# Opening of a decoder layer kernel: squares on two engines, their sums in PSUM, coefficients on ScalarE

## The chip, the cores and the metric

The kernel runs on all 8 NeuronCores of one Trainium2 chip at once. Its time is the device time of the slowest core in microseconds (us), the median of several executions. The kernel before took 593.79 us (median of 3 runs, 593.2 to 593.86). Of a core's engines five matter here: TensorE (PE in the profile, its weight loads PEld), VectorE (DVE), ScalarE (ACT), GpSimd (POOL), and SyncE (SP), which only issues DMA transfers.

## The reference

One layer of a decoder trunk, on 512 tokens of width 1024 in float32, with shift, scale and gate of every sub-layer computed from a conditioning vector c:

```python
c_act = silu(c)
mod = c_act @ ada_w + ada_b                # 9 x 1024 values: (shift, scale, gate) x 3
sh1, sc1, gt1, ... = split(mod, 9)
h = rms_norm(x, norm_ffn1) * (1 + sc1) + sh1        # rms_norm: x * rsqrt(mean(x*x) + 1e-6) * g
x = x + 0.5 * gt1 * (silu(h @ w_gate) * (h @ w_up)) @ w_down      # d_ff = 2816
x = x + gt2 * mixer(rms_norm(x, ...) * (1 + sc2) + sh2)           # two kinds of attention
x = x + 0.5 * gt3 * swiglu_2(rms_norm(x, ...) * (1 + sc3) + sh3)
y = rms_norm(x, norm_final)
```

The change touches what stands ahead of and at the start of the first gate and up product: the norm of x, the first 2 x 1024 values of `mod`, and the product's first four weight blocks.

## The kernel before

x is held transposed: `xT` has 8 blocks k of 128 channels (partitions) by 512 tokens. A sum over channels is thus a sum over 8 blocks and over partitions; the latter is done by TensorE with a column of ones.

Each product is made in float32 parts: an operand is split into a rounded part (`_hi`) and the rest (`_lo`), and three matmuls (hi x hi, hi x lo, lo x hi) accumulate in PSUM. ScalarE makes the rounded parts by a copy, VectorE the rests by a subtraction.

The opening, engine by engine (all lines are lines of the kernel before):

- **SP** (L380 to L403) issues in this order: small constants and c, the four quarters of x (two blocks k each, 512 KB), the adaLN rows of scale and shift for k = 0, and then in turn the lead weights of block k (512 KB: the k-th rows of the first four weight blocks, `LEAD = 4`) and the adaLN rows for k + 1 (1 MB, three buffers; from k = 3 on it waits for `pro_summed` of the block whose buffer it reuses). After them come the weight blocks from the fifth on.
- **ScalarE** squares the 8 blocks of x (L503 to L507) into two alternating buffers, copies half of the broadcast c out of PSUM, loads its table for the reciprocal root (L512), takes the root (L499), rounds the lead weights of k = 0 (L516), and then for each k rounds h (`norm_hi`, L490) and the lead weights of k + 1.
- **VectorE** adds the squares one by one into `tmpB` (L761), multiplies the adaLN rows of scale by c and sums them (`pro_sum`, L733), makes mean and epsilon (L693), three steps of a Newton iteration on the root (L699 to L701), the second `pro_sum`, then `norm_block` (L721), the rests of the lead weights (L752) and of h (`norm_lo`, L728). For each further k: two `pro_sum`, `norm_block`, `lead_part`, `norm_lo`.
- **GpSimd** adds bias and applies the gain to the scale and shift columns of each k (L423 to L427), and then issues the later adaLN loads.
- **TensorE** broadcasts c (L1156), runs one otherwise useless matmul per block of x (`warm`, L1151, 128 x 256), waits for the last addition of the squares, sums `tmpB` over partitions with 4 matmuls of one column (L1165), 2 warm matmuls, spreads the root's result to all partitions (L1140), 3 warm matmuls, then for k = 0 multiplies all 8 rounded products (L1187), then the 16 others (L1192, L1193), and for k = 1 to 7 waits for `lead_split` and `h_ready` (both rests) before its 24 products (L1122 to L1124). All instructions of an engine run in the order written.

Each matmul of plain float32 (all of L1140, L1151, L1156, L1165) appears in the trace as two weight loads and two matmuls.

## Time and profile before

| | us |
|---|---|
| median of 3 runs | 593.79 |
| the profiled execution, its own time | 593.95 |
| its span on the slowest core (core 1) | 592.1 |
| spans of the other cores | 589.3 to 591.2 |
| TensorE busy on core 1 | 573.3 (97%) |
| VectorE, ScalarE, GpSimd busy | 312.1, 166.9, 73.4 |

The span is the time from a core's first to its last instruction; the execution's time is 1.85 us more. Times inside the trace are counted from the start of the core's span. "Busy" of TensorE is not the same as working at its peak, as matmuls are pipelined and their ends are modelled. A timeline row says: start, duration of the group, engine, line, operation, what is written and read, shape, count, and in brackets how long the engine had been idle and what ended that. Rows are of core 1 unless their group says otherwise.

### The profile page before, as it was taken

The page shows a single profiled execution, that of the slowest core. Times are in us where ns is not written, and L with a number is a line of the kernel's source. Part 1 is how long each engine was busy: PE and PEld are TensorE (multiplying, and loading weights), DVE is VectorE, ACT ScalarE, POOL GpSimd, SP SyncE. Part 2 cuts the span into 40 slices and gives each one's busy share as a digit, 9 for nine tenths or more (in the row PEclk, how much of TensorE's full clock was granted, in tenths as well). Part 3 has the DMA queues.
Part 4 walks back from the last instruction along what each step waited for, and adds up shares of the span by engine and source line. Part 5 has one row for each costly group of instructions (what it writes and reads, how often), then busy time and mean ns, then how long its engine had stood idle before and what let it go on. Part 6 is the DMA issues. An engine that isn't in the chain of part 4 may idle for free.

```text
span 592.1 us, 7372 instructions; the slowest of 8 cores (589.3 to 592.1 us)
## 1 busy us (share of the span) xinstructions
PE 573.3 (97%) x3090; PEld 446.4 (75%) x3090; DVE 312.1 (53%) x466; ACT 166.9 (28%) x205; POOL 73.4 (12%) x115
## 2 busy tenths in 40 slices
PE   6899999999999999999999999999999999999994
PEld 3688888888888888888888889996678869643452
DVE  3998755475566575465635245454235778340111
ACT  4434432142143043034122223224134342120010
POOL 0223010110110111111100000006960000000000
PEclk9999999999999999999999999999999999999999
DMA  8999267757667666766754249489999789999991
GB/s 225 334 324 335 97 190 244 217 183 241 216 201 226 214 219 210 213 224 218 236 172 125 71 127 302 129 251 295 316 331 319 226 270 331 336 342 338 342 334 68
DMA packets 26770, 141.97 MB, mean 240 GB/s; under 512 B 3137, under 2 KB 3521, under 8 KB 16498
## 3 DMA queue, kind: packets, MB, share of 16 engines
q1 hardware_dynamic: 18674, 112.14, 59.4%
q0 software_dynamic: 8064, 29.36, 15.2%
q8 instruction: 24, 0.39, 0.3%
q14 instruction: 8, 0.07, 0.0%
HBM read 141.23 MB, written 0.26 MB: 239 GB/s over the span
## 4 chain that ended last, share of the span: by engine, by line
PE 87%; DMA 7%; DVE 3%; issue 0%; ACT 0%; SPq 0%; POOL 0%; DVEq 0%; ACTq 0%
PE bank L1122 24%; PE bank L1123 24%; PE bank L1124 24%; PE bank L1263 8%; DMA whi<-in_w_stream 6%; PE bank L1275 2%; DMA xT<-in_xt 2%; PE bank L1449 1%; PE bank L1369 1%; DVE h L728 1%; DVE tmpA L721 1%; PE bank L1298 1%; PE bank L1337 1%; PE bank L1348 0%; DVE tmpB L761 0%
## 5 line engine op out<-in xcount | busy, mean ns | idle before, releaser
L1122 PE MATMUL bank<-h,whi_lo 128*128 128x512 f32 (+2 forms) x336 | 127.1, 378 | 0.1
L1123 PE MATMUL bank<-h,whi_lo 128*128 128x512 f32 (+2 forms) x336 | 126.5, 376 | 0.0
L1124 PE MATMUL bank<-h,raw_lo 128*128 128x512 f32 x288 | 112.0, 389 | 0.0
L733 DVE SCALAR_TENSOR_TENSOR ada_ring<-ada_ring,c_row 128x1024 f32<-128x1024 f32 x56 | 68.0, 1223 | 79.2 <-DMA ada_ring<-in_ada_t 79.2
L688 DVE TENSOR_TENSOR raw_lo<-raw,whi_lo 128x2048 fp32r<-128x2048 f32 (+1 forms) x32 | 71.1, 2224 | 51.3 <-ACT whi_lo L483 51.3
L483 ACT ACTIVATE whi_lo<-raw 128x2048 fp32r<-128x2048 f32 (+1 forms) x32 | 59.5, 1860 | 82.7 <-DMA raw<-in_w_stream 79.3
L1122 PE MATMUL bank<-hid,whi_lo 128*128 128x512 f32 (+1 forms) x220 | 76.4, 347 | 0.0
L1123 PE MATMUL bank<-hid,whi_lo 128*128 128x512 f32 (+1 forms) x220 | 76.2, 347 | 0.0
L1124 PE MATMUL bank<-hid,raw_lo 128*128 128x512 f32 (+1 forms) x220 | 76.2, 347 | 0.0
L1122 PEld LDWEIGHTS bank<-h,whi_lo 128*128 128x128 f32 x336 | 63.2, 188 | 12.6 <-issue 1.0
L1123 PEld LDWEIGHTS bank<-h,whi_lo 128*128 128x128 f32 x336 | 63.2, 188 | 11.2
L1124 PEld LDWEIGHTS bank<-h,raw_lo 128*128 128x128 f32 x288 | 54.1, 188 | 11.1
L431 POOL DMA_DIRECT2D ada_ring<-in_ada_t x56 | 29.9, 534 | 216.9 <-DVE ada_ring L733 216.9
L538 ACT ACTIVATE hid<-tmpB 128x512 fp32r<-128x512 f32 x22 | 13.6, 635 | 124.1 <-DVE tmpB L796 124.1
L1122 PEld LDWEIGHTS bank<-hid,whi_lo 128*128 128x128 f32 x220 | 41.7, 189 | 5.2
L1124 PEld LDWEIGHTS bank<-hid,raw_lo 128*128 128x128 f32 x220 | 41.6, 189 | 5.2
L1123 PEld LDWEIGHTS bank<-hid,whi_lo 128*128 128x128 f32 x220 | 41.7, 189 | 5.1
L1122 PE MATMUL bank<-whi_lo,h 128*128 128x256 f32 (+2 forms) x104 | 32.0, 308 | 1.1 <-DVE xT L1000 1.1
L1124 PE MATMUL bank<-whi_lo,h 128*128 128x256 f32 (+2 forms) x104 | 31.1, 299 | 0.0
L1122 PE MATMUL bank<-h,lead_hi 128*128 128x512 f32 x56 | 21.9, 391 | 0.5 <-DVE h L728 0.5
L490 ACT ACTIVATE h<-tmpA,mod 128x256 fp32r<-128x256 f32 (+1 forms) x24 | 13.7, 581 | 30.6 <-DVE tmpA L721 30.6
L1122 PEld LDWEIGHTS bank<-whi_lo,h 128*128 128x128 f32 x104 | 19.7, 189 | 3.1 <-DVE xT L1000 1.4
(287 smaller groups left out, 764.2 us busy)
## 6 DMA issues: line engine op xcount, KB each, us to landing
raw<-in_w_stream SPq DMA_DIRECT2D x41, 1024.0 KB, 7.5
ada_ring<-in_ada_t POOLq DMA_DIRECT2D x56, 512.0 KB, 5.4
rawz<-in_w_stream SPq DMA_DIRECT2D x8, 1024.0 KB, 10.7
rawy<-in_w_stream SPq DMA_DIRECT2D x8, 1024.0 KB, 12.0
ada_pro<-in_ada_t SPq DMA_DIRECT2D x7, 1024.0 KB, 11.5
rawx<-in_w_stream SPq DMA_DIRECT2D x7, 1024.0 KB, 9.0
whi<-in_w_stream SPq DMA_DIRECT2D x5, 1024.0 KB, 20.3
lead<-in_w_stream SPq DMA_DIRECT2D x8, 512.0 KB, 13.6
```

Source lines behind the costliest of these rows:

```text
L431: pool.dma_start(ada_ring[:, s % 2, :], ada_t[(2 * KC + s) * P:(2 * KC + s + 1) * P, :]).then_inc(ada_landed[s % 2], 16)
L483: act.activation(hi_of(n), raw_of(n), ACT.Copy).then_inc(split_hi, 1)
L490: act.activation(h[:, 0, k, t_], tmpA[:, k % 2, t_], ACT.Identity, bias=mod[:, c0:c0 + 1]).then_inc(h_hi_ready, 1)
L538: act.activation(hid1[:, 0, 2 * i + f, :], tmpB[:, f, :], ACT.Copy).then_inc(hid_hi_ready, 1)
L688: dve.tensor_tensor(lo_of(n), raw_of(n), hi_of(n).bitcast(F32), ALU.subtract).then_inc(split_done, 1)
L721: dve.scalar_tensor_tensor(out=tmpA[:, k % 2, t_], in0=xT[:, k, t_], scalar=scale_a[:, r, k:k + 1], in1=m2[:, t_], op0=ALU.mult, op1=ALU.m ...
L733: return dve.scalar_tensor_tensor(out=w_, in0=w_, scalar=1.0, in1=c_row[:, :], op0=ALU.mult, op1=ALU.mult, accum_out=mod[:, at:at + 1])
L1122: pe.matmul(out_, a[0], b[0], start=first, stop=False)
L1123: pe.matmul(out_, a[0], b[1], start=False, stop=False)
L1124: return pe.matmul(out_, a[1], b[0], start=False, stop=last)
L1263: last = pe.matmul(banks[bank][s * OWN:(s + 1) * OWN, 0:w_], src[:, k, :], raw_of(n)[:, c0:c0 + w_], start=k == k_first, stop=k == k_last)
L1275: last = pe.matmul(banks[(0, 5)[h]][s * OWN:(s + 1) * OWN, 0:HALF], src[:, k, :], raw_of(n)[:, c0:c0 + HALF], start=k == 0, stop=k == nk - 1)
```

## The change

The squares of even blocks are made by ScalarE, those of odd blocks by VectorE, into `tmpA` and `tmpB`. No engine adds them: TensorE sums each block's squares over the partitions with 4 matmuls and accumulates over the 8 blocks in PSUM. A warm matmul follows blocks 0 to 4 alone; after the spread there are 5 in place of 3. ScalarE takes the root straight from PSUM, with scale 1/D and an epsilon from a column as bias; the Newton steps and the gain carry the factor D. ScalarE loads its root table ahead of the squares. The coefficients of scale and shift move from GpSimd to ScalarE, one instruction each. Both `pro_sum` of k = 0 now stand behind the Newton steps. The lead weights of k = 0 are rounded after h, in two halves, the first of which frees the first products. For k = 1 to 7 TensorE multiplies the 8 rounded products as soon as the rounded parts are there, then the other 16.

```diff
         @block.gpsimd
-            pool.wait_ge(gain_ready, 2)
-            for k in range(KC):
-                pool.wait_ge(scale_summed, k + 1)
-                pool.tensor_tensor(scale_a[:, 0, k:k + 1], mod[...], cols[...], ALU.add).then_inc(pro_added, 1)
-                pool.wait_ge(pro_added, k + 1)
-                pool.tensor_tensor(scale_a[:, 0, k:k + 1], scale_a[:, 0, k:k + 1], gain_1[:, k:k + 1], ALU.mult).then_inc(scale_ready, 1)
-                pool.wait_ge(pro_summed, k + 1)
-                pool.tensor_tensor(mod[:, k:k + 1], mod[:, k:k + 1], cols[...], ALU.add).then_inc(pro_ready, 1)
+            pool.wait_ge(pro_summed, KC)
...
         @block.scalar
-            for k in range(KC):
-                act.wait_ge(x_landed[k // 2], 16)
-                if k >= 3:
-                    act.wait_ge(sq_used, k - 2)
-                act.activation(tmpA[:, k % 2, :] if k else tmpB[:, 0, :], xT[:, k, :], ACT.Square).then_inc(sq_ready, 1)
+            act.wait_ge(data_landed, 32)
+            act.activation(tail_norm[:, 1, :], ones_ident[:, 0:TB], ACT.Abs_reciprocal_sqrt)
+            for k in range(0, KC, 2):
+                act.wait_ge(x_landed[k // 2], 16)
+                if k >= 4:
+                    act.wait_ge(sq_used, k - 3)
+                act.activation(tmpA[:, k // 2 % 2, :], xT[:, k, :], ACT.Square).then_inc(sq_even, 1)
...
-            root_of(0, first_norm[:, 2, :], first_norm[:, 0, :])
-            lead_part(0)
-            for k in range(KC):
-                act.wait_ge(pro_ready, k + 1)
-                norm_hi(0, k)
-                if k == 0:
-                    act.activation(tmpB[:, 0, :], banks[6][:, :], ACT.Copy).then_inc(rstd_copied, 1)
-                if k + 1 < KC:
-                    lead_part(k + 1)
+            def lead_scale(k):
+                act.wait_ge(scale_summed, k + 1)
+                act.activation(scale_a[:, 0, k:k + 1], mod[...], ACT.Identity, scale=gain_1[:, k:k + 1], bias=cols[...]).then_inc(scale_ready, 1)
+            def lead_shift(k):
+                act.wait_ge(pro_summed, k + 1)
+                act.activation(mod[:, k:k + 1], mod[:, k:k + 1], ACT.Identity, bias=cols[...]).then_inc(pro_ready, 1)
+                act.wait_ge(pro_ready, k + 1)
+            act.wait_ge(gain_ready, 3)
+            act.wait_ge(ss_done, 1)
+            act.activation(first_norm[:, 2, :], banks[7][:, 0:TB], ACT.Abs_reciprocal_sqrt, scale=1.0 / D, bias=eps).then_inc(root_ready, 1)
+            lead_scale(0)
+            lead_shift(0)
+            norm_hi(0, 0)
+            act.wait_ge(lead_landed[0], 16)
+            act.activation(lead_hi[:, 0, 0:T], lead_raw[:, 0, 0:T], ACT.Copy).then_inc(lead_first, 1)
+            act.activation(lead_hi[:, 0, T:D], lead_raw[:, 0, T:D], ACT.Copy).then_inc(lead_rounded, 1)
+            act.activation(tmpB[:, 0, :], banks[6][:, :], ACT.Copy).then_inc(rstd_copied, 1)
+            for k in range(1, KC):
+                lead_scale(k)
+                act.wait_ge(lead_landed[k], 16)
+                act.activation(lead_hi[:, k, :], lead_raw[:, k, :], ACT.Copy).then_inc(lead_rounded, 1)
+                lead_shift(k)
+                norm_hi(0, k)
...
         @block.vector
-            for k in range(1, KC):
-                dve.wait_ge(sq_ready, k + 1)
-                if k >= 2:
-                    dve.wait_ge(sq_used, k - 1)
-                dve.tensor_tensor(tmpB[:, 0, :], tmpB[:, 0, :], tmpA[:, k % 2, :], ALU.add).then_inc(sq_used, 1)
+            for k in range(1, KC, 2):
+                dve.wait_ge(x_landed[k // 2], 16)
+                if k >= 4:
+                    dve.wait_ge(sq_used, k - 3)
+                dve.tensor_tensor(tmpB[:, k // 2 % 2, :], xT[:, k, :], xT[:, k, :], ALU.mult).then_inc(sq_odd, 1)
...
+            dve.wait_ge(root_ready, 1)
+            root, work = first_norm[:, 2, :], first_norm[:, 3, :]
+            step(dve.tensor_tensor(work, root, root, ALU.mult))
+            step(dve.scalar_tensor_tensor(out=work, in0=banks[7][:, 0:TB], scalar=D * EPS, in1=work, op0=ALU.add, op1=ALU.mult))
+            dve.scalar_tensor_tensor(out=first_norm[:, 1, :], in0=work, scalar=-3.0 * D, in1=root, op0=ALU.add, op1=ALU.mult).then_inc(rstd_ready, 1)
             dve.wait_ge(c_copied, 1)
             pro_sum(0, 1)
-            variance(0, first_norm[:, 0, :], banks[7][:, 0:TB])
-            rstd_m2(0, *(first_norm[:, j, :] for j in (1, 2, 3, 0)), ready=rstd_ready)
             pro_sum(0, 0)
             dve.wait_ge(scale_ready, 1)
             dve.wait_ge(rstd_spread, 1)
             norm_block(0, 0, banks[6][:, :])
+            norm_lo(h1, 0, 0)
             lead_part(0)
-            norm_lo(h1, 0, 0)
...
         @block.tensor
-            for k in range(KC - 1):
-                pe.wait_ge(x_landed[k // 2], 16)
-                pe.wait_ge(sq_ready, k + 1)
-                warm(k, 1)
-            pe.wait_ge(x_landed[KC // 2 - 1], 16)
-            pe.wait_ge(sq_used, KC - 1)
-            for b in range(TB):
-                last = pe.matmul(banks[7][:, b:b + 1], tmpB[:, 0, b * P:(b + 1) * P], ones[:, 0:1], start=True, stop=True)
-            last.then_inc(ss_done, 1)
+            for k in range(KC):
+                pe.wait_ge(sq_odd if k % 2 else sq_even, k // 2 + 1)
+                src = (tmpB if k % 2 else tmpA)[:, k // 2 % 2, :]
+                for b in range(TB):
+                    last = pe.matmul(banks[7][:, b:b + 1], src[:, b * P:(b + 1) * P], ones[:, 0:1], start=k == 0 and b == 0, stop=k == KC - 1 and b == TB - 1)
+                if k < KC - 1:
+                    last.then_inc(sq_used, 1)
+                else:
+                    last.then_inc(ss_done, 1)
+                if k < KC - 3:
+                    pe.wait_ge(x_landed[k // 2], 16)
+                    warm(k, 1)
             warm(0, 2)
             pe.wait_ge(rstd_ready, 1)
             spread_blocks(6, first_norm, range(TB))
-            warm(4, 3)
+            warm(4, 5)
...
-            pe.wait_ge(lead_rounded, 1)
+            pe.wait_ge(lead_first, 1)
             pe.wait_ge(h_hi_ready, 1)
             for n in range(LEAD):
+                if n == 2:
+                    pe.wait_ge(lead_rounded, 1)
...
             for k in range(1, KC):
+                pe.wait_ge(lead_rounded, k + 1)
+                pe.wait_ge(h_hi_ready, k + 1)
+                for n in range(LEAD):
+                    for f in range(2):
+                        pe.matmul(gate_up_bank(n, f), w(n, k * 256 + f * P, P)[0], h1[:, 0, k, :], start=False, stop=False)
                 pe.wait_ge(lead_split, k + 1)
                 pe.wait_ge(h_ready, k + 1)
                 for n in range(LEAD):
-                    last = gate_up(n, k)
+                    for f in range(2):
+                        pe.matmul(gate_up_bank(n, f), w(n, k * 256 + f * P, P)[0], h1[:, 1, k, :], start=False, stop=False)
+                        last = pe.matmul(gate_up_bank(n, f), w(n, k * 256 + f * P, P)[1], h1[:, 0, k, :], start=False, stop=k == KC - 1)
```

## Rows read from the trace of the kernel before

**Rows 1.** The page: engines busy; then the chain that ended last, by engine.
```profile
PE 573.3 (97%) x3090; PEld 446.4 (75%) x3090; DVE 312.1 (53%) x466; ACT 166.9 (28%) x205; POOL 73.4 (12%) x115
PE 87%; DMA 7%; DVE 3%; issue 0%; ACT 0%; SPq 0%; POOL 0%; DVEq 0%; ACTq 0%
```

**Rows 2.** Stretches: length, busy us (count) per engine, granted clock, DMA share, GB/s.
```profile
27.30:60.00 32.70, 32.70 (x144) 27.08 (x145) 29.78 (x43) 13.47 (x14) 9.87 (x20) 1.00 0.99 331
60.00:460.00 400.00, 399.94 (x2105) 332.91 (x2104) 212.59 (x298) 113.84 (x125) 61.33 (x85) 1.00 0.68 214
```

**Rows 3.** Timeline of the squares, their additions and the sums over partitions.
```profile
8.12 0.63 ACT L507 ACTIVATE tmpB<-xT 128x512 f32<-128x512 f32 x1 [4.24 <-DMA xT<-in_xt]
...
12.68 3.08 DVE L761 TENSOR_TENSOR tmpB<-tmpB,tmpA 128x512 f32<-128x512 f32 x4 [0.56 <-ACT tmpA L507]
...
14.26 0.63 ACT L507 ACTIVATE tmpA<-xT 128x512 f32<-128x512 f32 x1 [0.16 <-DVE tmpB L761]
...
15.87 0.97 PEld L1165 LDWEIGHTS bank<-ones_ident,tmpB 128*128 128x128 f32 x8 [1.37 <-issue]
15.90 1.02 PE L1165 MATMUL bank<-ones_ident,tmpB 128*128 128x1 f32 x8 [0.99 <-DVE tmpB L761]
```

**Rows 4.** Timeline of TensorE alone, warm matmuls early and late; their first weight loads.
```profile
9.88 2.77 PE L1151 MATMUL bank<-xT 128*128 128x256 f32 x6
...
19.07 1.46 PE L1151 MATMUL bank<-xT 128*128 128x256 f32 x6
...
8.86 0.50 PEld L1151 LDWEIGHTS bank<-xT 128*128 128x128 f32 x2 [1.68 <-DMA xT<-in_xt]
```

**Rows 5.** Lines L1151 and L1165: duration min/median/max in ns.
```profile
L1151 PEld LDWEIGHTS bank<-xT x24: 186/190/337, 8.9 to 19.9; 128*128 128x128 f32 x24
L1165 PE MATMUL bank<-ones_ident,tmpB x8: 242/250/250, 15.9 to 16.7; 128*128 128x1 f32 x8
```

**Rows 6.** Core 3: stretches as in Rows 2, and its spread on the timeline.
```profile
14.00:17.40 3.40, 2.55 (x15) 1.87 (x14) 2.82 (x6) 2.26 (x5) 0.38 (x2) 1.00 0.91 304
17.40:20.80 3.40, 3.38 (x13) 2.74 (x12) 2.23 (x7) 1.06 (x1) 0.19 (x1) 0.50 1.00 347
...
17.88 1.78 PEld L1140 LDWEIGHTS bank<-ones_ident,first_norm 128*128 128x128 f32 x8 [0.58 <-DVE first_norm L701]
17.88 2.08 PE L1140 MATMUL bank<-ones_ident,first_norm 128*128 128x128 f32 x8
```

**Rows 7.** Timeline from the root to the first product.
```profile
17.16 0.21 ACT L499 ACTIVATE first_norm<-first_norm 128x4 f32<-128x4 f32 x1 [0.75 <-DVE first_norm L693]
...
17.86 0.16 DVE L701 SCALAR_TENSOR_TENSOR first_norm<-first_norm 128x4 f32<-128x4 f32 x1
...
18.14 1.06 ACT L516 ACTIVATE lead_hi<-lead 128x1024 fp32r<-128x1024 f32 x1 [0.78 <-DMA lead<-in_w_stream]
...
19.20 0.38 SPq L387 DMA_DIRECT2D ada_pro<-in_ada_t  x1
...
19.35 0.75 DVE L721 SCALAR_TENSOR_TENSOR tmpA<-xT,scale_a,bank 128x512 f32<-128x512 f32 x1 [0.18 <-PE bank L1140]
...
20.19 0.72 ACT L490 ACTIVATE h<-tmpA,mod 128x512 fp32r<-128x512 f32 x1 [0.99 <-DVE tmpA L721]
20.82 0.58 ACT L524 ACTIVATE tmpB<-bank 128x512 f32<-128x512 f32 x1
...
21.06 2.09 PE L1187 MATMUL bank<-h,lead_hi 128*128 128x512 f32 x8 [0.53 <-ACT h L490]
```

**Rows 8.** Timeline of block k = 1, from its adaLN sums to its first product.
```profile
21.81 1.22 DVE L733 SCALAR_TENSOR_TENSOR ada_pro<-ada_pro,c_row 128x1024 f32<-128x1024 f32 x1
...
24.61 0.75 DVE L721 SCALAR_TENSOR_TENSOR tmpA<-xT,scale_a,tmpB 128x512 f32<-128x512 f32 x1 [0.42 <-POOL scale_a L425]
...
27.07 1.22 DVE L733 SCALAR_TENSOR_TENSOR ada_pro<-ada_pro,c_row 128x1024 f32<-128x1024 f32 x1
...
27.30 0.47 PE L1122 MATMUL bank<-h,lead_hi 128*128 128x512 f32 x1 [0.53 <-DVE h L728]
```

More of the change, by code:

```diff
@@ L123, in build @@
         first_norm = sb("first_norm", [P, 4, TB])
-        sb("x_room", [P, X_ROOM])
+        eps = sb("x_room", [P, X_ROOM])[:, 0:1]
         xT, x_lo = twice("xT", [P, KC, T])
@@ L226, in build @@
         cact_ready, c_spread, c_copied, q_zero = sem("cact_ready"), sem("c_spread"), sem("c_copied"), sem("q_zero")
-        sq_ready, sq_used, ss_done, var_ready, ln_ready, root_ready = (
-            sem("sq_ready"), sem("sq_used"), sem("ss_done"), sem("var_ready"), sem("ln_ready"), sem("root_ready"))
+        sq_ready, sq_even, sq_odd, sq_used, ss_done, var_ready, root_ready = (
+            sem("sq_ready"), sem("sq_even"), sem("sq_odd"), sem("sq_used"), sem("ss_done"), sem("var_ready"), sem("root_ready"))
         pro_summed, ada_used, mod_ready = sem("pro_summed"), sem("ada_used"), sem("mod_ready")
@@ L497, in root_of @@
             def root_of(r, dst, var):
-                act.wait_ge(var_ready, r + 1)
+                act.wait_ge(var_ready, r)
                 act.activation(dst, var, ACT.Abs_reciprocal_sqrt).then_inc(root_ready, 1)
@@ L509, in _ @@
                     act.wait_ge(c_spread, 1)
                     act.activation(c_row[:, T:D], banks[5][:, :], ACT.Copy).then_inc(c_copied, 1)
-            act.wait_ge(data_landed, 32)
-            act.activation(tail_norm[:, 1, :], ones_ident[:, 0:TB], ACT.Abs_reciprocal_sqrt)
-            def lead_part(k):
+            def lead_scale(k):
+                act.wait_ge(scale_summed, k + 1)
+                act.activation(scale_a[:, 0, k:k + 1], mod[:, KC + k:KC + k + 1], ACT.Identity, scale=gain_1[:, k:k + 1],
+                               bias=cols[:, C_B + KC + k:C_B + KC + k + 1]).then_inc(scale_ready, 1)
@@ L693, in variance @@
                 dve.tensor_scalar(var, ss, 1.0 / D, EPS, ALU.mult, ALU.add).then_inc(var_ready, 1)
-                dve.wait_ge(var_ready, r + 1)
+                dve.wait_ge(var_ready, r)
             def rstd_m2(r, dst, root, work, var, ready=None):
@@ L754, in _ @@
             dve.wait_ge(data_landed, 32)
-            dve.tensor_scalar(gain_1[:, :], cols[:, C_G:C_G + KC], -0.5, None, ALU.mult).then_inc(gain_ready, 1)
-            dve.tensor_scalar(cols[:, C_B + KC:C_B + 2 * KC], cols[:, C_B + KC:C_B + 2 * KC], 1.0, None, ALU.add).then_inc(gain_ready, 1)
-            for k in range(1, KC):
-                dve.wait_ge(sq_ready, k + 1)
-                if k >= 2:
-                    dve.wait_ge(sq_used, k - 1)
-                dve.tensor_tensor(tmpB[:, 0, :], tmpB[:, 0, :], tmpA[:, k % 2, :], ALU.add).then_inc(sq_used, 1)
+            dve.tensor_scalar(gain_1[:, :], cols[:, C_G:C_G + KC], -0.5 / D, None, ALU.mult).then_inc(gain_ready, 1)
+            dve.tensor_scalar(eps, ones_ident[:, 0:1], EPS, None, ALU.mult).then_inc(gain_ready, 1)
+            dve.wait_ge(gain_ready, 1)
+            lift = cols[:, C_B + KC:C_B + 2 * KC]
+            dve.scalar_tensor_tensor(out=lift, in0=lift, scalar=1.0, in1=gain_1[:, :], op0=ALU.add, op1=ALU.mult).then_inc(gain_ready, 1)
+            for k in range(1, KC, 2):
[3 more added lines that the diff above has]
+                dve.tensor_tensor(tmpB[:, k // 2 % 2, :], xT[:, k, :], xT[:, k, :], ALU.mult).then_inc(sq_odd, 1)
                 if k == 1:
@@ L823, in _ @@
                         if b:
-                            dve.wait_ge(sq_ready, KC + b + 1)
+                            dve.wait_ge(sq_ready, b + 1)
                             if b >= 2:
@@ L856, in tail_add @@
                     n_ = KC - 2 + 2 * e + dd
-                    dve.wait_ge(sq_ready, KC + n_ + 1)
+                    dve.wait_ge(sq_ready, n_ + 1)
                     dve.wait_ge(sq_added, n_ - 1)
@@ L1460, in own_sum @@
             def own_sum(q):
-                pe.wait_ge(sq_ready, 2 * KC + 2 + q)
+                pe.wait_ge(sq_ready, KC + 2 + q)
                 pe.matmul(banks[7][:, 0:OWN], ones, nrm[:, 1, :], start=True, stop=False)
```

7 lines of the change are left out of this document (3 added, 4 removed).

## The prediction

> **What bounds the kernel now.** I read the page's first and fourth parts first. They show TensorE busy for 97% of the span and carrying 87% of the chain that ended last [rows 1]. Then I cut the span into stretches. From 27.30 us to 60 us TensorE is busy without a gap, 144 matmuls in 32.70 us, which is 0.227 us each, and from 60 to 460 it is idle for 0.06 us [rows 2]. So nothing that other engines or DMA do between 27.30 and 460 counts. Behind that, loads take part, but they go into buffers that TensorE frees, so I let a shift of the opening pass to the end in full. The whole question is when TensorE starts the products of block k = 1, at 27.30 in the trace before. The third view is the timeline of the opening. The reader should follow one chain in it: the first quarter of x lands at 8.1; VectorE adds the squares one after the other and ends at 15.76; four one-column matmuls, 8 pairs of weight load and matmul in the trace, run from 15.90 to 16.92 [rows 3]; then come mean, root, Newton steps, spread, `norm_block`, rounding of h, and the first product at 21.06 [rows 7]. From there to 27.30 are 6.24 us for 24 products that at 0.227 need 5.45; the rest is a wait of TensorE for the rests of h and of the lead weights [rows 8].
>
> **The change: sums over partitions on TensorE, the term that decides.** The additions on VectorE go, and with them at most 16.92 − 14.9 = 2 us of the chain (the last square ends at 14.89 [rows 3]). In their place TensorE does 4 one-column matmuls for each of 8 blocks: 32 matmuls, 64 pairs, where there were 8. Each needs its own load of 128 x 128 weights, since the squares are the stationary operand. The weight loads of the old sums come (0.97 − 0.19) / 7 = 0.111 us apart [rows 3, 5], though only one column follows each. So a block costs 8 x 0.111 = 0.89 us at the clock of that moment, and 8 blocks 7.1 us, all on one engine in order.
>
> What the clock is at that moment matters. The warm matmuls run (2.77 − 0.63) / 5 = 0.43 us apart around 10 to 12 us, and (1.46 − 0.38) / 5 = 0.216 apart around 19.5 [rows 4]; 0.63 and 0.38 are the durations of one at either rate. That is the 1.2 and the 2.4 GHz level, whatever the granted clock of a stretch that early says. Before the clock rose TensorE ran 256-column matmuls back to back. In the new order it mostly loads weights. Core 3 says how the chip takes that: from 14.0 to 17.4, where sums and few warm matmuls stood between waits, it kept the clock at 1.00; in the next stretch it was granted 0.50 [rows 6], and its spread has weight loads (1.78 − 0.33) / 7 = 0.21 apart. Core 1, with a little less of sums and more of warm matmuls in that time, did not fall. I therefore expect the lower level all through the new sums.
>
> No row shows a one-column pair at the lower level. From below it is bounded by 0.11, the rate at the upper level; from above by 0.21, core 3's spread, in which 128 columns follow each load. Nearest is the first pair of loads of the first warm matmul, at the lower level: 0.50 − 0.34 = 0.16 apart [rows 4, 5]. I take 0.17. The Trainium skill (TensorE: Matmul & The Clock Gate, section "LDWEIGHTS (loading the stationary operand)") gives a weight load as its columns over 1.2 GHz, 107 ns for 128, so the same at both levels. At the upper one the trace's 0.111 agrees, and by it the sum below would be 3.9 us less, but loads last 337 ns at the lower level against 186 to 190 at the upper, which speaks against it.
>
> The sum, from the first pair at 8.86 (when the first square is done and c is broadcast; the new order changes neither):
> - 64 x 0.17 = 10.9, and 5 warm matmuls of two instructions, 10 x 0.43 = 4.3: the sums are issued by 24.1 and complete at 24.2, where the trace before has 16.92. Squares are never late: ScalarE and VectorE need 4 x 0.6 us each.
> - Root and Newton steps: 17.16 to 18.02 is 0.86 us [rows 7]. The mean's instruction (0.2) goes. The result is there at 25.1.
> - TensorE is by then in `warm(0, 2)`, 4 x 0.43 = 1.7, until 25.8; the spread takes 1.8 and 0.3 to its result: 27.9.
> - VectorE now has both `pro_sum` of k = 0 behind the Newton steps, 2.4 us (21.81 to 24.19 [rows 8]): 27.5. One of them lay beside the sums before. Here the spread hides the second; with the clock up it would not, and the move costs 1.1.
> - `norm_block` at 28.0. From there to the first product were 21.06 − 19.35 = 1.71. Now half of the lead weights (0.58, the time of a 512-column copy) is rounded between; before, all of it (1.06) stood ahead of h [rows 7]. That adds 0.45: 30.15.
> - TensorE stands in the 5 warm matmuls that follow the spread: from 27.5, 10 x 0.43 = 4.3 to 31.8, or 2.2 to 29.7 with the clock up. Since 24.1 it has run without a pause, and I expect the rise within the five. I take 31.1; ends 30.15 and 31.8.
> - 24 products for k = 0: 5.45, if h is ready. VectorE: rest of h, rest of lead weights (waits for the second half, about 30.7) to 31.9, two `pro_sum` to 34.3, `norm_block`, rounding: 36.0. TensorE gets there at 36.55, so no wait; products of k = 1 begin at 36.55 against 27.30.
>
> That is 9.25 us later. The profiled execution took 593.95, of which 592.1 is the span and 1.85 lies around it, so 603.2; the median is 0.16 below the profiled one: 603.0 us.
>
> **The change: what costs or gains nothing.** Rounded products first for k = 1 to 7: same count, same loads; gain only where TensorE waits for a rest, which is once, before k = 1 (0.5 us, within the 6.24 above). GpSimd's two hops become one ScalarE instruction each of some 0.2 (nearest: the root, 0.21). VectorE saves its wait of 0.42 per block [rows 8]; its block then takes about 4.8 in place of 5.2, but TensorE's 5.45 hides either. ScalarE has 1.06 + 0.73 + 0.5 per block, hidden likewise. Queued behind `lead_scale` are the rounding of lead weights and of h; behind TensorE's first wait for sums its whole stream. GpSimd's later loads wait for the last `pro_sum`, as in effect before. SP's load for k = 3 waits for the first `pro_sum` of shift (issued 19.20 [rows 7]), now 27.5; the queue will run dry for a moment. Cover: block 3 is needed by TensorE at 31.1 + 3 x 5.45 = 47.4. If that cover were gone, a late landing would show as a wait at k = 3. The table load moved ahead of the squares lies in ScalarE's wait for x.
>
> **Rivals.**
> 1. *The clock rises as before, at about 12.8.* For: TensorE never idles in the new order. The Trainium skill (same page, section "Why this matters for your kernels") asks for no idle gaps between matmuls to keep the upper level, and the new stream has none. Against: core 3 [rows 6]. Then the last 6 blocks cost 0.89 each and 3 warm matmuls 0.43: sums done at 19.85, Newton result 20.8, both `pro_sum` 23.2, first product 25.45, k = 1 at 31.15 (h is last): +3.85, 597.8 us.
> 2. *One-column pairs cost 0.11 at either clock*, the clock staying low: sums 20.3, first product about 27, k = 1 about 32.5: +5.2, 599 us.
> 3. *Not slower: x's arrival hides the sums.* If blocks came so slowly that each was summed before the next, only the last two would count. The last quarter of x lands by 13.5: squares 14.1, two sums 15.9, result 16.8, `pro_sum` 19.2, first product 21.3, k = 1 at 27.0, −0.3: 593.6 us. It decides where a block with its warm matmul costs under the 0.8 us between blocks of x; at the upper level it costs 1.32. Only a sum far cheaper than rows 3 say would do it.
>
> **How the numbers follow.** Chances: 0.62 for the forecast (603.0), 0.24 for rival 1, 0.06 for rival 2, 0.05 for rival 3, 0.03 for anything else. A change of 0.2% (1.2 us) is about what a measurement of this kernel can tell. Only rival 3 and surprises lie under +1.2. So slower 0.93, the same 0.04, faster 0.03. The range: from below rival 1, 597.0, up to 0.21 per pair (+2.6) with the clock late into the products (+0.9): 606.5.
>
> **What would show it.** The one-column matmuls should stretch from 8.9 to about 24, with 0.17 between pairs, and warm matmuls between them 0.43 apart; the root near 24.3 and the first product near 31. ScalarE and VectorE should idle between squares, waiting for TensorE (`sq_used`). A granted clock of 1.00 with pairs 0.11 apart and a first product near 25.5 means rival 1. If TensorE waits for squares, rival 3 holds and the main step is wrong. A new idle time of TensorE behind k = 1 would show a cover gone, and a gap between the shift at k = 1 and the shift of the end would show that the tail absorbs or adds.

## The result

The change made the kernel slower: 626.93 us (median of 6 executions, 626.4 to 632.78) against 594.17 of the kernel before (median of 6 executions, 593.2 to 611.58), a ratio of 1.0562 with a 95% interval from 1.054 to 1.0584. The forecast was 603.0 with a range up to 606.5. The direction and the opening's mechanism were as foretold; most of the loss was not in the forecast at all. Some executions of either kernel are longer by about 20 us or more because one or more pairs of neighbouring cores are granted 0.81 of TensorE's clock for a while: all 6 of the changed kernel are, on 23 of 24 pairs, and of the 6 of the kernel before one took 611.58.

The page of the changed kernel, first, second and fourth part (in the second each digit is a fortieth of the span, for PEclk the granted clock in tenths):

```profile
PE 609.9 (98%) x3146; PEld 481.7 (77%) x3146; DVE 309.2 (49%) x463; ACT 169.9 (27%) x218; POOL 63.0 (10%) x91
...
PEclk9988888888888999999999999999999999999999
...
PE 91%; DMA 6%; DVE 2%; ACT 0%; issue 0%; SPq 0%; DVEq 0%; ACTq 0%
```

Against [rows 1] TensorE is busy 36.6 us more, with 56 matmuls more in 3146, and it carries 91% of the chain where it carried 87%. The row of digits shows what a mean would hide: the 8s begin within the first tenth of the span and end after a third of it. The stretches of core 1 give them a length (columns as in [rows 2]):

```profile
26.40:32.37 5.97, 5.97 (x19) 5.16 (x20) 3.98 (x9) 2.15 (x6) 0.00 (x0) 1.00 0.24 47
32.37:36.19 3.82, 3.82 (x18) 3.17 (x18) 3.53 (x5) 1.86 (x5) 0.00 (x0) 1.00 0.99 284
...
36.19:199.40 163.21, 163.21 (x624) 135.83 (x622) 99.36 (x130) 51.77 (x65) 14.00 (x26) 0.81 0.64 191
```

The 1.00 of the first stretch is not a level that was read: the trace has its first change of the clock at 32.37, and what runs before has the durations of 1.2 GHz. From 36.19 to 199.4 the clock was granted at 0.81, a third state besides the 1.2 and 2.4 GHz levels. TensorE made 624 products there, 163.21 / 624 = 0.2616 us each, where [rows 2] have 0.2271. That is 163.21 x (1 − 0.2271 / 0.2616) = 21.5 us. All eight cores had such a stretch, each for 163 or 164 us; the spans are 622.8 to 624.6.

The opening, on the timeline of core 1 (it answers to [rows 3, 7]):

```profile
7.20 0.63 ACT L502 ACTIVATE tmpA<-xT 128x512 f32<-128x512 f32 x1 [1.80 <-DMA xT<-in_xt]
...
8.50 1.87 PE L1176 MATMUL bank<-ones_ident,tmpA 128*128 128x1 f32 x8
...
13.03 0.69 DVE L772 TENSOR_TENSOR tmpB<-xT 128x512 f32<-128x512 f32 x1 [2.79 <-PE bank L1176]
...
15.58 0.63 ACT L502 ACTIVATE tmpA<-xT 128x512 f32<-128x512 f32 x1 [3.50 <-PE bank L1176]
...
22.96 1.83 PEld L1176 LDWEIGHTS bank<-ones_ident,tmpA 128*128 128x128 f32 x8
...
24.67 1.83 PEld L1176 LDWEIGHTS bank<-ones_ident,tmpB 128*128 128x128 f32 x8
...
26.68 0.26 ACT L521 ACTIVATE first_norm<-bank,x_room 128x4 f32<-128x4 f32 x1 [10.46 <-PE bank L1176]
...
29.99 3.50 PE L1165 MATMUL bank<-xT 128*128 128x256 f32 x10
...
30.32 0.75 DVE L729 SCALAR_TENSOR_TENSOR tmpA<-xT,scale_a,bank 128x512 f32<-128x512 f32 x1 [0.50 <-PE bank L1154]
...
31.79 0.61 ACT L526 ACTIVATE lead_hi<-lead 128x512 fp32r<-128x512 f32 x1
...
33.14 2.21 PE L1206 MATMUL bank<-h,lead_hi 128*128 128x512 f32 x8
...
39.23 0.96 PE L1218 MATMUL bank<-h,lead_hi 128*128 128x512 f32 x3
```

The reader is to see that the squares wait for TensorE and no longer the other way round (ScalarE idle for 3.50 us before its fourth square, VectorE for 2.79), that the last two sets of sums start 24.67 − 22.96 = 1.71 us apart, so a pair costs 0.214, that ScalarE then stood idle for 10.46 us before the root, and that the warm matmuls behind the spread, 10 instructions from 29.99, reach to the first product, after h and the first half of the lead weights were ready at 32.40. The last sums end at 24.73 + 1.85 = 26.58 (their matmuls start 0.06 behind the loads shown), where [rows 3] have 16.92; the first product begins at 33.14 instead of 21.06 [rows 7]. The products of k = 1 begin at 39.23 instead of 27.30 [rows 8]. Of the 626.4 − 593.95 = 32.45 us between the profiled executions, 11.9 are lost by then and 20.5 behind it; of the 11.9, 0.4 is already the clock's, as the products from 36.19 to 39.23 ran at 0.81.

### The profile page after: what moved, and what is told of

The parts are those of the page before. It is cut to its first block, busy times and chain, and to the rows that moved or that the text cites. A ratio compares the mean times of both kernels' runs of the same rounds, so it can differ in the third digit from the quotient of the medians.

```text
span 624.6 us, 7462 instructions; the slowest of 8 cores (622.8 to 624.6 us)
## 1 busy us (share of the span) xinstructions
PE 609.9 (98%) x3146; PEld 481.7 (77%) x3146; DVE 309.2 (49%) x463; ACT 169.9 (27%) x218; POOL 63.0 (10%) x91
## 4 chain that ended last, share of the span: by engine, by line
PE 91%; DMA 6%; DVE 2%; ACT 0%; issue 0%; SPq 0%; DVEq 0%; ACTq 0%
PE bank L1136 22%; PE bank L1138 21%; PE bank L1137 21%; PE bank L1289 7%; DMA whi<-in_w_stream 5%; PE bank L1224 2%; PE bank L1218 2%; PE bank L1223 2%; PE bank L1176 2%; PE bank L1165 2%; PE bank L1301 2%; PE bank L1475 1%; PE bank L1395 1%; PE bank L1324 1%; PE bank L1363 1%; PE bank L1170 1%
## 5 line engine op out<-in xcount | busy, mean ns | idle before, releaser
L1136 PE MATMUL bank<-h,whi_lo 128*128 128x512 f32 (+2 forms) x336 | 133.6, 398 | 0.1
L1137 PE MATMUL bank<-h,whi_lo 128*128 128x512 f32 (+2 forms) x336 | 133.0, 396 | 0.0
L1138 PE MATMUL bank<-h,raw_lo 128*128 128x512 f32 x288 | 118.5, 412 | 0.0
L1136 PEld LDWEIGHTS bank<-h,whi_lo 128*128 128x128 f32 x336 | 67.7, 202 | 13.2 <-issue 1.1
L1137 PEld LDWEIGHTS bank<-h,whi_lo 128*128 128x128 f32 x336 | 67.8, 202 | 12.0
L1138 PEld LDWEIGHTS bank<-h,raw_lo 128*128 128x128 f32 x288 | 58.6, 203 | 12.0
L1138 PE MATMUL bank<-whi_lo,h 128*128 128x256 f32 (+2 forms) x104 | 31.1, 299 | 0.0
L1224 PE MATMUL bank<-h,lead_lo 128*128 128x512 f32 x56 | 24.3, 433 | 0.0
L1223 PE MATMUL bank<-h,lead_hi 128*128 128x512 f32 x56 | 24.3, 433 | 0.0
## 6 DMA issues: line engine op xcount, KB each, us to landing
whi<-in_w_stream SPq DMA_DIRECT2D x5, 1024.0 KB, 20.5
```

The source lines that it names most:

```text
L1136: pe.matmul(out_, a[0], b[0], start=first, stop=False)
L1137: pe.matmul(out_, a[0], b[1], start=False, stop=False)
L1138: return pe.matmul(out_, a[1], b[0], start=False, stop=last)
L1223: pe.matmul(gate_up_bank(n, f), w(n, k * 256 + f * P, P)[0], h1[:, 1, k, :], start=False, stop=False)
L1224: last = pe.matmul(gate_up_bank(n, f), w(n, k * 256 + f * P, P)[1], h1[:, 0, k, :], start=False, stop=k == KC - 1)
```

## Experiments

Each was run beside the kernel before, on one chip per set; the sets fell on different chips. Where the clock is in question I count pairs of neighbouring cores (0-1, 2-3, 4-5, 6-7) that had a mean clock under 0.985 in an execution; 0.95 in the mean is one stretch at 0.81. "Theory L" and the others are named in the expectations as they stood.

### Set 1: the parts, and the rise of the clock

**e1: the order of products alone.**
```diff
             for k in range(1, KC):
-                pe.wait_ge(lead_split, k + 1)
-                pe.wait_ge(h_ready, k + 1)
-                for n in range(LEAD):
-                    last = gate_up(n, k)
+                pe.wait_ge(lead_rounded, k + 1)
+                pe.wait_ge(h_hi_ready, k + 1)
+                for n in range(LEAD):
+                    for f in range(2):
+                        pe.matmul(gate_up_bank(n, f), w(n, k * 256 + f * P, P)[0], h1[:, 0, k, :], start=False, stop=False)
+                pe.wait_ge(lead_split, k + 1)
+                pe.wait_ge(h_ready, k + 1)
...
```


> The kernel before with one part of the change: for k = 1 to 7 the 8 rounded products first, then the other 16. Theory O (the order of the products, eight banks in a row with rounded parts alone, draws more and brings the granted clock of 0.81): the stretch at 0.81 of some 163 us appears here too, about 22 us more, 615 us. Theory L (the late rise of the clock brings it, the order does nothing): granted clock 0.998, TensorE no longer waits before k = 1, 593 to 594 us, at most 0.5 us under before.

Measured: 592.93 us, ratio 0.9954 (0.9937 to 0.9971); 0.81 on 0 of 16 pairs. Theory O falls. The part is a gain, 2.5 us between the medians, where I had given it 0.5; f4 below accounts for 0.9 of that, and the rest I cannot place. The traces put a gain in the same place: from the first product to k = 1 the cores of e1 take 5.54 to 5.57 us, those of the kernel before 6.24 to 6.28.

**e2: the kernel before without its 12 warm matmuls.**
```diff
-                warm(k, 1)
...
-            warm(0, 2)
...
-            warm(4, 3)
```


> The kernel before without any of the warm matmuls of the opening (7 beside the squares, 2 and 3 around the spread). TensorE should then stand at the 1.2 GHz level until the products run, and rise while they run on all cores. Theory L (0.81 follows a rise of the clock that falls into dense products, whatever made it late): a stretch at 0.81 on most cores, 15 to 30 us more, 609 to 624 us, though no sum was moved. Theory S (something in the one-column sums themselves or their accumulation brings it): clock 1.00 after the rise; only the products at 1.2 GHz cost, 3 to 4 us of products at half speed or 1.5 to 3 us more, 595 to 597 us.

Measured: 596.14 us, ratio 1.0015 (1.0004 to 1.0027); 0.81 on 0 of 40 pairs. Theory L as stated falls: here the clock rose in the middle of the products, at 25 to 29 us on all cores, and nothing followed. The time is the one that theory S gave; g3 will show that 0.81 comes without the sums too.

**e3: the changed kernel with the clock raised first.**
```diff
+            pe.wait_ge(x_landed[0], 16)
+            warm(0, 8)
             for k in range(KC):
                 pe.wait_ge(sq_odd if k % 2 else sq_even, k // 2 + 1)
...
-                if k < KC - 3:
+                if k < KC - 1:
                     pe.wait_ge(x_landed[k // 2], 16)
-                    warm(k, 1)
+                    warm(k, 2)
```


> The changed kernel with the clock raised ahead of the sums: 8 warm matmuls on the first block of x before them, and 2 after each block's sums but the last in place of 1 after the first five. All the rest as changed. Theory L: the clock rises by 15 us, stays, no 0.81; pairs 0.11 apart, sums end at about 28, first product at about 33, so 8 to 12 us over before, 602 to 606 us. Theories S and O: 0.81 for 163 us as in the changed kernel, 625 to 630 us.

Measured: 605.65 us, ratio 1.017 (1.0153 to 1.0187), in the executions without 0.81; 3 of 20 pairs had it. The time is the one that theory L gave, but the 3 pairs speak against its rule: in the execution traced the clock rose on every core between 11.5 and 15.0 us, long before the products. With the clock up, the same sums run at half the price. Two rows of its core 6, TensorE on the timeline:

```profile
19.89 0.95 PE L1178 MATMUL bank<-ones_ident,tmpB 128*128 128x1 f32 x8
20.70 1.11 PE L1165 MATMUL bank<-xT 128*128 128x256 f32 x4
```

A set of 8 pairs is over in 20.70 − 19.89 = 0.81 us, against 1.71 in the changed kernel. So the price of a pair follows the clock, 0.10 to 0.11 at the upper level and 0.214 at the lower, and there is no price of 0.17 in between. The warm matmuls that it took to get and keep the clock up gave it all back.

**e4: only the squares on two engines and the sums in PSUM.**
```diff
-            for k in range(KC - 1):
-                pe.wait_ge(x_landed[k // 2], 16)
-                pe.wait_ge(sq_ready, k + 1)
-                warm(k, 1)
...
+            for k in range(KC):
+                pe.wait_ge(sq_odd if k % 2 else sq_even, k // 2 + 1)
+                src = (tmpB if k % 2 else tmpA)[:, k // 2 % 2, :]
+                for b in range(TB):
+                    last = pe.matmul(banks[7][:, b:b + 1], src[:, b * P:(b + 1) * P], ones[:, 0:1], start=k == 0 and b == 0, stop=k == KC - 1 and b == TB - 1)
...
```


> The kernel before with only the squares on two engines and their sums by TensorE in PSUM (with 5 warm matmuls beside them as in the change). Mean, root, coefficients, order as before. Forecast's theory: sums end at 26.5 with pairs 0.213 apart, opening some 9 to 10 us late. Theory L: 0.81 as well, in all 620 to 627 us. If the rest of the change (order, coefficients, five warm matmuls behind the spread) is needed for 0.81: 602 to 604 us.

Measured: 604.44 and 605.51 us without 0.81, ratio 1.0163 (1.0143 to 1.0184); the other two executions, 624.73 and 640.81, had it on 4 of their 8 pairs, 4 of 16 in all. The squares on two engines with their sums in PSUM alone carry the loss of the opening: the changed kernel has 1.0166 below in f1 (604.9 / 595.0).

### Set 2: the changed kernel again, and its other parts

**f1: the changed kernel, unaltered.**

> The changed kernel once more, unaltered, as the base on the chip of this set. Theory C (the 0.81 stretch is a matter of the chip it ran on): 603 to 605 us and 0.998 on most pairs of cores. Theory K (it belongs to this kernel): 0.95 mean clock on nearly all cores, 625 to 628 us, as in the first six executions, against 4 of 16 pairs of cores with the sums in PSUM alone.

Measured: 605.24 and 604.51 us in two of four executions, 624.92 and 625.42 in the others, with one pair of cores at 0.95 in each: 2 of 16 pairs. The kernel before had 4 of 52. This is the run that parts the two losses. Its cores' spans and clocks in a clean execution:

```profile
core 4: 602.5 us, clock 0.997
core 5: 603.3 us, clock 0.998
core 6: 601.6 us, clock 0.997
```

And its slowest core, TensorE on the timeline from the sums to the products:

```profile
25.18 1.85 PE L1176 MATMUL bank<-ones_ident,tmpB 128*128 128x1 f32 x8
26.89 2.05 PE L1165 MATMUL bank<-xT 128*128 128x256 f32 x4
28.73 1.90 PE L1154 MATMUL bank<-ones_ident,first_norm 128*128 128x128 f32 x8
30.44 2.35 PE L1165 MATMUL bank<-xT 128*128 128x256 f32 x10
32.88 2.14 PE L1206 MATMUL bank<-h,lead_hi 128*128 128x512 f32 x8
...
38.54 1.63 PE L1218 MATMUL bank<-h,lead_hi 128*128 128x512 f32 x6
```

The same opening up to the first product to within 0.3 us, and 603.3 us of span against 592.1: 11.2 us for the opening alone. The rest of the 33 us is the clock.

**f2: all the rest of the change, without the sums in PSUM.**
```diff
-                dve.tensor_tensor(tmpB[:, k // 2 % 2, :], xT[:, k, :], xT[:, k, :], ALU.mult).then_inc(sq_odd, 1)
+                dve.tensor_tensor(tmpB[:, 0, :], tmpB[:, 0, :], tmpA[:, k % 2, :], ALU.add).then_inc(sq_used, 1)
...
-                src = (tmpB if k % 2 else tmpA)[:, k // 2 % 2, :]
...
+            pe.wait_ge(sq_used, KC - 1)
+            for b in range(TB):
+                last = pe.matmul(banks[7][:, b:b + 1], tmpB[:, 0, b * P:(b + 1) * P], ones[:, 0:1], start=True, stop=True)
```


> The change without its sums in PSUM: squares on ScalarE, additions on VectorE and one set of sums as before; root, coefficients on ScalarE, rounded halves, order of products and five warm matmuls behind the spread as changed. The forecast's terms: the late pro_sum of k = 0 costs 1.1, the half rounding 0.45, the wait before k = 1 returns 0.5, mean 0.2: products of k = 1 within 1 us of before, 593 to 595.5 us. Theory K2 (the rest brings the 0.81): some pairs of cores at 0.95, over 610 us.

Measured: 593.86 to 596.23 us in the 7 executions without 0.81, ratio 1.001 (0.9991 to 1.0028); 8 of 44 pairs had 0.81. The rest is worth nothing in sum, as its terms said; since e1 holds a gain of 0.46%, the late `pro_sum` and the late rounding should lose about as much, which no run shows by itself.

**f3: three warm matmuls behind the spread.**
```diff
-            warm(4, 5)
+            warm(4, 3)
```


> The changed kernel with 3 warm matmuls behind the spread in place of 5. Opening: TensorE was in them until 33.1 on core 1, h and the first half are ready at 32.4, so the first product 0.5 to 0.8 us earlier. If the two extra matmuls bring the 0.81 (more work without a pause, or cores closer together): few pairs of cores at 0.95, about 604 us. If not: as the changed kernel, 625 to 627 us.

Measured: 604.54 us (603.83 to 604.68), ratio 1.0156 (1.0139 to 1.0173), 0 of 16 pairs. Against 2 of 16 in f1 this does not tell apart what it was made for. The first product begins at 32.3 to 33.0 us on its cores, in f1 at 32.3 to 33.2, so the 0.5 to 0.8 us that I expected of the shorter row did not come.

**f4: the old order of products.**
```diff
-                pe.wait_ge(lead_rounded, k + 1)
-                pe.wait_ge(h_hi_ready, k + 1)
...
+                pe.wait_ge(lead_split, k + 1)
+                pe.wait_ge(h_ready, k + 1)
+                for n in range(LEAD):
+                    last = gate_up(n, k)
```


> The changed kernel with the old order of the products for k = 1 to 7. If the order together with the late start brings the 0.81: 604 to 606 us and clock 0.998. If the order plays no part: as the changed kernel, 625 to 628 us.

Measured: one execution without 0.81, 605.42 us; 4 of 16 pairs had it in the others (625.62, 625.58 and 670.47 us). The order plays no part in the clock. TensorE on core 3 shows what it returns:

```profile
33.55 2.20 PE L1206 MATMUL bank<-h,lead_hi 128*128 128x512 f32 x8
...
40.08 0.47 PE L1136 MATMUL bank<-h,lead_hi 128*128 128x512 f32 x1 [0.70 <-DVE h L736]
```

Here 6.53 us lie between the first product and k = 1, with the wait of 0.70 for the rest of h; in f1, on the core shown, the same distance is 5.66. All cores agree: 6.28 to 6.62 us here, 5.64 to 5.68 in f1.

### Set 3: a late start with the clock up, and a better kernel

**g3: the kernel before, 25 more warm matmuls behind the spread.**
```diff
-            warm(4, 3)
+            warm(4, 28)
```


> The kernel before with 25 more warm matmuls behind the spread (28 in place of 3): products begin as late as in the changed kernel, at 31 to 32 us, but at the 2.4 GHz level since 12 to 15 us, and no sums moved. 25 x 0.43 = 10.8 us, less the idle 0.5 before the products and the wait of 0.5 before k = 1: 603.5 to 605 us where no pair falls to 0.81. If a long stretch of TensorE without a pause ahead of the products brings 0.81: a quarter or more of the pairs at 0.95. If it takes the rise of the clock next to the products: none.

Measured: 628.49 to 646.74 us, 0.81 on 16 of 16 pairs. Stretches of core 2:

```profile
19.00:25.50 6.50, 6.50 (x32) 5.72 (x31) 6.08 (x10) 2.99 (x4) 1.44 (x3) 1.00 1.02 362
25.50:31.00 5.50, 5.50 (x24) 4.66 (x22) 5.16 (x8) 1.78 (x2) 1.44 (x3) 0.81 0.99 342
```

The first product of this core begins at 30.9. The clock fell to 0.81 at 25.5, while TensorE had run nothing but warm matmuls behind the spread; on the other cores it fell at 25.1 to 26.5, ahead of their products too. The kernel before had 0.81 on 21 of 44 pairs on this chip. So products are not needed for it, nor a late rise (this core had the upper level since 13.7), nor sums in PSUM.

**g2: the changed kernel on this chip.**

> The changed kernel unaltered on one more chip, to count how often pairs of cores are granted 0.81. Theory C (chip and chance): at most a quarter of the pairs, the others' spans 601 to 603 us and the executions without it 604 to 605.5 us. Theory K (the kernel alone): nearly all pairs, 625 to 628 us.

Measured: 626.69 to 646.29 us, 0.81 on 24 of 24 pairs, in the profiled one with a second stretch on four cores, after 440 or 519 us. The kernel before had it on those 21 of 44 pairs, with a median of 612 us. Theory C and theory K are both half right: chips differ widely, and on this one the changed kernel has it twice as often as the kernel before.

**g1: meant to beat both.**
```diff
# against f2's kernel
+            act.wait_ge(lead_landed[0], 16)
+            act.activation(lead_hi[:, 0, :], lead_raw[:, 0, :], ACT.Copy).then_inc(lead_rounded, 1)
             lead_shift(0)
             norm_hi(0, 0)
-            act.wait_ge(lead_landed[0], 16)
-            act.activation(lead_hi[:, 0, 0:T], lead_raw[:, 0, 0:T], ACT.Copy).then_inc(lead_first, 1)
-            act.activation(lead_hi[:, 0, T:D], lead_raw[:, 0, T:D], ACT.Copy).then_inc(lead_rounded, 1)
...
+            dve.wait_ge(c_copied, 1)
+            pro_sum(0, 1)
             dve.wait_ge(root_ready, 1)
...
-            dve.wait_ge(c_copied, 1)
-            pro_sum(0, 1)
             pro_sum(0, 0)
...
-                warm(k, 1)
+                warm(k, 2 if k >= 4 else 1)
...
-            warm(4, 5)
+            warm(4, 3)
```


> Meant to beat both: the kernel before with the parts of the change that returned something (order of products for k = 1 to 7, root straight from PSUM, coefficients on ScalarE, root table early) and without those that cost (sums in PSUM, both pro_sum behind the Newton steps, lead weights rounded after h), and with a second warm matmul beside squares 4, 5 and 6, so that fewer cores fall to the 1.2 GHz level before the products. If the spread of the cores in the kernel before (one or two at 0.990 to 0.995 in most executions, 592 to 594 us, others at 588 to 590) comes of that fall: slowest core 589 to 591 and 591 to 592.5 us. If the second warm matmul only delays the sums: 593 to 595 us.

Measured: 592.66 and 592.63 us without 0.81; the four others, 608.03 to 613.39, had it on 7 of 24 pairs in all, against 21 of 44 for the kernel before. No clean execution of the kernel before fell on this chip, so there was no ratio to take; h4 below gives one. No core of the traces of g1 and h4 fell to the lower level ahead of its products, as core 3 of the kernel before did [rows 6] and as 3 of 8 cores did in f2, which is what the second warm matmul was there for (one execution of each kernel is traced).

### Set 4: what stands directly ahead of the products

**h1: the changed kernel as base; h2: without any warm matmul; h3: the kernel before without any (e2 again); h4: g1 again.**
```diff
# h2, i2
                 if k < KC - 1:
                     last.then_inc(sq_used, 1)
...
-                if k < KC - 3:
-                    pe.wait_ge(x_landed[k // 2], 16)
-                    warm(k, 1)
-            warm(0, 2)
...
-            warm(4, 5)
```


> The changed kernel as the base of this chip. On a chip of the kind of g2: nearly all pairs of cores at 0.95 or less, over 625 us. On one of the kind of f1: 604 to 606 us in half or more of the executions.

> The changed kernel without any warm matmul in the opening. The 5 beside the sums took 4.3 us at the lower level: sums end at about 22.2, first product at about 27 to 28 at the 1.2 GHz level, rise in the products, k = 1 at about 35. Where no pair is at 0.81: 601 to 603 us. If the stretch of warm matmuls ahead of the products brings 0.81: clearly fewer pairs than in h1. If the late start close together brings it: as many as in h1.

> The kernel before without warm matmuls, on this chip. It had 0.81 on none of 40 pairs on the first chip it ran on. If warm matmuls ahead of the products bring 0.81: no or few pairs here either, also where the kernel before has it on half, 595 to 597 us, and faster than before there. If not: as often as the kernel before.

> g1's kernel again: the parts of the change that returned something, and a second warm matmul beside the last squares. Executions without 0.81: 592 to 593.5 us, against 593.3 to 596.5 of the kernel before, so 0.3 to 0.5% faster. Pairs at 0.81: as often as before or less.

Measured, with 4 of 76 pairs in the kernel before on this chip:

| | us without 0.81 | pairs at 0.81 |
|---|---|---|
| h1 changed | none of 6 executions | 10 of 24 |
| h2 changed, no warm | 601.53 to 602.62 (3 of 4) | 2 of 16, both in one execution |
| h3 before, no warm | 595.91 to 597.86 (10 of 10) | 0 of 40 |
| h4 g1's kernel | 591.45 to 594.37 (9 of 10) | 2 of 40, both in one execution |

Within one execution of h1 the comparison needs no second kernel. Core 6, then core 4 of it, the same stretch:

```profile
60.00:195.80 135.80, 135.80 (x518) 113.00 (x518) 74.21 (x92) 39.48 (x43) 12.94 (x24) 0.81 0.56 175
...
60.00:195.80 135.80, 135.80 (x601) 112.45 (x600) 86.67 (x108) 45.04 (x49) 15.59 (x29) 1.00 0.64 209
```

518 matmuls against 601 in the same 135.8 us, on two cores of one die that run the same program, and their spans are 623.9 and 600.9. Core 6 begins k = 1 at 39.31 us and core 4 at 37.88, as its first product comes 0.86 later and the clock falls at 35.18; from there to their ends are 584.6 and 563.0 us. So at least 21.6 of the 23.0 us between the spans lie where only the clock parts these cores.

### Set 5: which warm matmuls

**i1: the changed kernel as base; i2: h2 again; i3: only the 7 behind the sums taken away.**
```diff
# i3
-            warm(0, 2)
             pe.wait_ge(rstd_ready, 1)
             spread_blocks(6, first_norm, range(TB))
-            warm(4, 5)
```


> The changed kernel as the base of this chip: a tenth of the pairs at 0.81 on chips like f1's, four tenths to all on chips like h1's and g2's; 604 to 606 us without it.

> The changed kernel without any warm matmul. If the stretch ahead of the products brings 0.81: clearly fewer pairs than in i1, 601.5 to 603 us. If it is the chip: as many as in i1.

> The changed kernel without the 2 and 5 warm matmuls behind the sums, with the 5 beside them. Sums end at 26.5 as in the changed kernel, first product at about 31.5 at the lower level, rise in the products. Where no pair is at 0.81: 605 to 607 us. If the stretch directly ahead brings 0.81: as few pairs as in i2. If the warm matmuls beside the sums do: as many as in i1.

| | us | ratio | pairs at 0.81 |
|---|---|---|---|
| before | 595.05 | | 0 of 44 |
| i1 changed, all with 0.81 | 626.27 | 1.0526 (1.0492 to 1.056) | 11 of 24 |
| i2 no warm | 602.41 | 1.0123 (1.0103 to 1.0142) | 0 of 24 |
| i3 none behind the sums | 605.79 | 1.0185 (1.0165 to 1.0205) | 0 of 20 |

i3 keeps the sums, the 5 warm matmuls beside them, the late start and the order, and lacks only the 7 warm matmuls behind the sums. The count is by executions too: 6 of 6 of i1 had 0.81, none of the 6 of i2 and the 5 of i3. i3 runs 20.5 us faster than the changed kernel on the same chip, though its cores start k = 1 at 38.9 to 40.1 us, those of i1 at 37.6 to 39.0. Core 4 of i3, TensorE on the timeline:

```profile
24.86 1.84 PE L1176 MATMUL bank<-ones_ident,tmpB 128*128 128x1 f32 x8
27.71 2.08 PE L1154 MATMUL bank<-ones_ident,first_norm 128*128 128x128 f32 x8 [1.00 <-DVE first_norm L780]
32.04 3.78 PE L1204 MATMUL bank<-h,lead_hi 128*128 128x512 f32 x8 [2.26 <-ACT lead_hi L526]
...
36.84 0.40 PE L1210 MATMUL bank<-h,lead_lo 128*128 128x512 f32 x1
```

TensorE is idle twice, for 1.00 and 2.26 us, the first 8 products take 3.78 us at the lower level instead of some 2, and from 36.84 on a product lasts 0.40 (0.63 before): the clock rose in the products, and it stayed.

## Why the forecast was wrong, step by step

- *Where the time is decided.* Right. TensorE's products bound the kernel behind the opening, and where no 0.81 came the shift of k = 1 reached the end whole: from the start of k = 1 to the end of the span are 564.8 us in the kernel before on core 1 (592.1 − 27.30 [rows 8]) and 564.8 in f1 on its slowest core (603.3 − 38.54).
- *The sums become a chain on TensorE, at the lower level of the clock.* Right, and the likeliest case was the one that came; rivals 1, 2 and 3 are all excluded by the rows of the changed kernel: the pairs are 0.214 apart to the last, and the squares wait for TensorE. (Rival 1's sum has a slip that decides nothing: +3.85 gives 597.6, not 597.8.)
- *0.17 per pair.* Mis-sized: 0.214, my upper bound. 64 x 0.044 = 2.8 us. The half-level spread of core 3 [rows 6] had the right price, and I set it aside because 128 columns follow each load there. What I took instead was one interval between two loads [rows 4], not the rate of a series; e3 beside the changed kernel shows that a pair with a single column costs twice as much at half the clock. The Trainium skill (TensorE: Matmul & The Clock Gate, section "LDWEIGHTS (loading the stationary operand)") puts a load at its columns over 1.2 GHz, which for 128 columns gives an estimate of 107 ns. The runs have 0.10 to 0.11 us at the upper level and 0.214 at the lower.
- *Root, Newton steps, both `pro_sum`.* Forecast 0.9 and 2.4; 26.68 to 27.53 is 0.85, and 27.45 to 29.82 is 2.4. Right.
- *The warm matmuls behind the spread, first product.* 31.1 forecast, 33.14 came; TensorE was in them until then, as said. With the pairs at 0.214 and the start 0.36 earlier it would have been 33.5.
- *Products of k = 0, no wait before k = 1.* 5.45 forecast, 5.66 in f1. Right to 0.2; in the changed kernel 6.09, as the clock fell among them.
- *Covers.* No wait of TensorE appeared behind k = 1. The queue did run dry, as said: 0.24 of the DMA engines' time from 26.40 to 32.37 in the changed kernel, and no block was late for it.
- *A shift passes to the end and nothing else changes.* This is the step that failed. It took the clock behind the opening as given, at 1.00, since [rows 2] show it so. In the changed kernel it was granted at 0.81 for 163 us on every core, 21.5 us. I took TensorE's clock to be at one of two levels and asked only which one the sums would get. The Trainium skill (the same page, section "Part 1: The HAM clock gate (the "warmup" mystery)") names a third state of 13/16 in which a die of busy cores is held. The traces have 0.8125. It belonged among the rivals, on the slower side. By the page, which has it last as long as the load, I estimate that it would have cost up to 564.8 x (0.2616 / 0.2271 − 1) = 86 us behind k = 1; in the changed kernel it ended after 163 us with the load unchanged. Where the page has a whole die held, the runs have pairs of cores: in h1 cores 0, 1, 6 and 7 were held and 2 to 5 not.

The range failed for the same reason: it reached from one price of a pair to the other and had no term for the work behind the opening, which is 95% of the span.

What the runs settle on the clock: on one chip, the 7 warm matmuls between the sums and the products make the difference between 11 of 24 pairs and 0 of 44 (i1 against i2 and i3), and on another chip a long row of warm matmuls there brings it without any product and without any late rise (g3). What they do not settle: i2 and i3 also start their products at the lower level, so it may be that what counts is a start of dense work at the upper level; the kernel before does start so, after 3 warm matmuls, and had 0.81 on 0 of 52, 4 of 52, 21 of 44, 4 of 76 and 0 of 44 pairs on five chips. The moment of the rise does not part held cores from free ones: in the traces of h1 and i1 the clock rose at 30.9 to 32.2 us on the cores that were held and at 29.2 to 32.7 on the others. Why the cores of one execution part, why chips differ this much, and why a stretch lasts 159 to 165 us each time, all stay open.

## What to carry to other kernels

Turning a sum of eight terms on VectorE into eight accumulating one-column matmuls swaps additions of some 0.8 us (four took 3.08 [rows 3]) for weight loads, 8 per 128 x 512 tile in float32, on the engine that everything waits for; count the loads at the clock that this very work will leave the engine with. Keep-warm matmuls are no free filler: e2 and h3 (1.0039, 1.0025 to 1.0053) show them worth 0.15 to 0.4% here, and a run of them straight into dense products on all cores cost 20.5 us on one chip (i1 against i3), while on the chip of f1 half of the changed kernel's executions ran without that loss. Of the change, the order of the products is worth keeping: rounded products first gave 0.9954 (0.9937 to 0.9971), and with the other cheap parts and one more warm matmul beside the last squares (g1, h4) 591.45 to 594.37 us, 0.9977 (0.9959 to 0.9995), 0.2% faster than the kernel before and clear of the changed one.

## What the runs showed of the hardware

- A third state of the granted clock, 0.81 (0.8125 in the traces), entered by two neighbouring cores together (35.98 and 36.19 us on cores 0 and 1 of the changed kernel, each by its own count, and 163.22 us long on both), held for 159 to 165 us unless the kernel ended first, sometimes again later. Products of 512 columns take 0.2616 us in it and 0.2271 outside.
- A load of 128 x 128 float32 weights that nothing hides costs 0.10 to 0.11 us at 2.4 GHz and 0.214 at 1.2 GHz per pair of load and one-column matmul.
- How often 0.81 comes depends on the chip as much as on the kernel: none to 48% of the pairs for the same kernel before. A comparison of two kernels that differ in this way needs several chips: the first session's ratio of 1.056 and f1's 1.017 are the same code.
